# Causal convolution as four 32-wide matmuls on shifted copies, with row traffic on POOL and re-spaced halo tiles

**Profile.** The page is one execution under the profiler, slowest core; times in us unless marked ns, Lnnn a source line. Parts: engine busy times, 40 slices in busy tenths (PEclk is TensorE's granted clock), DMA queues, the critical chain, the costliest instruction groups (busy, mean ns, idle before and its releaser), DMA issues.

```text
span 1165.2 us, 24826 instructions; the slowest of 8 cores (1153.5 to 1165.2 us)
## 1 busy us (share of the span) xinstructions
PE 1038.2 (89%) x7432; PEld 525.4 (45%) x7432; DVE 725.9 (62%) x1223; ACT 680.3 (58%) x892; POOL 534.3 (46%) x621
## 2 busy tenths in 40 slices
PE   4889999898897979999989977669999999999982
PEld 1456454445454444645556442224444444444430
DVE  1454477677556858667956555646566667786454
ACT  1216567687756758777434466846776666762221
POOL 5336445355333434444746643403343544556654
PEclk9899999899989999999999997979999999999997
DMA  9997352444323353324354346875974666464622
GB/s 152 205 204 162 79 112 79 90 125 109 76 62 81 85 110 118 96 75 101 109 137 145 96 71 99 126 129 102 223 125 77 115 130 118 106 127 121 140 80 106
DMA packets 88880, 134.13 MB, mean 115 GB/s; under 512 B 15024, under 2 KB 40880, under 8 KB 88752
## 3 DMA queue, kind: packets, MB, share of 16 engines
q0 software_dynamic: 36880, 60.11, 33.2%
q1 hardware_dynamic: 51872, 72.45, 20.4%
HBM read 168.76 MB, written 8.45 MB: 152 GB/s over the span
## 4 chain that ended last, share of the span: by engine, by line
PE 66%; DMA 12%; DVE 9%; issue 5%; ACT 4%; POOL 2%; DVEq 1%; SPq 0%; ACTq 0%; POOLq 0%
PE p L612 21%; PE p L750 13%; PE p L740 8%; PE p L817 5%; DMA s_ACC<-rd 5%; PE pSS L778 4%; PE p L696 3%; DMA s_knks<-s_knks 3%; DVE s_RR L1092 3%; PE p L808 3%; DMA s_XT<-xT 2%; PE p L660 2%; DVE s_RR L1086 2%; PE pSS L626 2%; DMA rd<-s_rc 2%
## 5 line engine op out<-in xcount | busy, mean ns | idle before, releaser
L750 PE MATMUL p<-s_XT,s_wA 128*128 128x512 bf16 (+1 forms) x1088 | 257.9, 386 | 30.6 <-DMA s_XT<-xT 20.8
L1283 POOL TENSOR_TENSOR s_t<-s_knks,s_tabs 128x512 f32<-128x512 bf16 x120 | 151.5, 1269 | 106.4 <-DMA s_knks<-s_knks 95.2
L1291 POOL TENSOR_SCALAR_AFFINE_SELECT s_PP<-s_PP 128x512 bf16<-128x512 bf16 x96 | 71.6, 745 | 276.5 <-ACT s_PP L845 276.4
L750 PEld LDWEIGHTS p<-s_XT,s_wA 128*128 128x128 bf16 x1088 | 100.3, 100 | 168.1 <-issue 70.3
L1001 DVE SCALAR_TENSOR_TENSOR s_t<-p,s_cst,s_tabs 128x512 f32<-128x512 f32 x120 | 86.7, 734 | 118.6 <-ACT s_knks L929 112.5
L929 ACT ACTIVATE s_knks<-p,s_cst 128x512 bf16<-128x512 f32 x120 | 80.2, 672 | 131.5 <-PE p L750 109.7
L612 PE MATMUL p<-s_XT,s_wA 128*128 128x512 bf16 x624 | 146.6, 389 | 7.8 <-DVE s_knks L1104 7.8
L740 PE MATMUL p<-s_wA,s_XT 128*128 128x128 bf16 x1952 | 132.0, 228 | 7.3 <-DVE s_t L1001 6.1
L740 PEld LDWEIGHTS p<-s_wA,s_XT 128*128 128x128 bf16 x1952 | 123.4, 125 | 26.3 <-issue 24.1
L1012 DVE TENSOR_TENSOR s_KQV<-s_t 128x512 bf16<-128x512 f32 x120 | 101.7, 847 | 43.8 <-POOL s_t L1283 42.9
L845 ACT ACTIVATE s_PP<-pSS 128x1024 bf16<-128x1024 f32 x96 | 99.5, 1037 | 35.1 <-PE pSS L640 34.3
(11 more groups left out here) (124 smaller groups left out, 1758.3 us busy)
## 6 DMA issues: line engine op xcount, KB each, us to landing
s_tabs<-tab SPq DMA_DIRECT2D x126, 256.0 KB, 3.8
s_wA<-win POOLq DMA_DIRECT2D x117, 256.0 KB, 6.0
s_knks<-s_knks SPq DMA_DIRECT2D x232, 64.0 KB, 2.3
s_tabs<-win POOLq DMA_DIRECT2D x50, 256.0 KB, 5.6
s_XT<-xT POOLq DMA_DIRECT2D x7, 1024.0 KB, 54.5
s_ACC<-xres SPq DMA_DIRECT2D x10, 512.0 KB, 6.8
y<-s_ACC SPq DMA_DIRECT2D x10, 512.0 KB, 2.7
s_ACC<-rd SPq DMA_DIRECT2D x16, 256.0 KB
```

What stands on the lines that cost most here:

```text
L750: ins = pe.matmul(dst[:, 0:cols], lhsT=w[:, 128 * kc:128 * kc + 128], rhs=xcols(kc, lo, cols), start=(kc == 0), stop=(kc == 7))
L1283: pool.tensor_tensor(out=t2[i % NT2][:, 0:cols], in0=ks[i % NKN][:, 0:cols], in1=tab[e % NTAB][:, 512:512 + cols], op=ALU.mult).then_inc(s ...
L1291: pool.affine_select(out=p[:, :, 0, :], in_=p[:, :, 0, :], pattern=[[0, 4], [-1, 128]], base=0, channel_multiplier=1, compare_op=ALU.is_ge ...
```

**Starting point.**

- median of 3 runs: 1171.29 us (1167.57 to 1205.64)
- the profiled execution: 1166.74 us, span 1165.2 us
- PE / DVE / ACT / POOL busy: 89% / 62% / 58% / 46%
- PE in the chain that ended last: 66% of the span
- DMA, DVE in that chain: 12%, 9%
- mean granted TensorE clock: 0.961

**Reference program.**

```python
proj = x @ w_in[l] + b_in[l]
q, k, v, g_attn, u_lru, g_lru, gate_logits = jnp.split(proj, SPLIT_POINTS, axis=-1)
# branch A: rotary q/k, banded attention, groups (window, dilation) = (128,1), (512,4), (2048,16)
...
y_a = attn @ w_attn_proj[l]
# branch B
u = causal_depthwise_conv(u_lru, conv_w[l], conv_b[l])     # y_t = sum_j w[j] x_{t-3+j} + b, j = 0..3
h = rg_lru(u, lru_wr[l], lru_br[l], lru_wi[l], lru_bi[l], lru_lambda[l])
y_b = (h * jax.nn.silu(g_lru)) @ w_lru_proj[l]
gates = jax.nn.sigmoid(gate_logits).reshape(B, S, N_BRANCHES, D)
merged = gates[:, :, 0] * y_a + gates[:, :, 1] * y_b
out = merged @ w_out[l] + b_out[l]
x = layer_norm(DEEPNORM_ALPHA * x + out, ln_gain[l], ln_bias[l])
```

**Modification.** The conv no longer uses diagonals that DVE builds. SyncE copies the U tile into a tile U4 by four DMAs: group g of 32 channels goes to 128 partitions, as 32 channels by four shifts, 512 columns. PE then runs four matmuls of 128 rows by 32 columns, one a group, each writing 32 partitions of the bank, with stationary tiles TW loaded once. U4 is a single buffer. In the last loop DVE in place of ACT reads the conv's bank for the first 11 tiles. Halo tiles come every 3.6 slots rather than in pairs every 7.2, and the conv of a tile comes 4 slots after its `lru_in` (2 before), its gates 6 (4 before). Rows are loaded and stored by POOL's queue, and the last three rows have homes of their own. The streamed weights have 5 and 9 buffers rather than 6 and 10.

```diff
-    _a = UNIT_AT[2] + 2 + 72 * (_t // 2) // 10 + 2 * (_t % 2)
-    R_U[_a], R_C[_a + 2], R_G[_a + 4], R_X[_a + 5] = _t, _t, _t, _t
+    _a = UNIT_AT[2] + 2 + 36 * _t // 10
+    R_U[_a], R_4[_a + 1], R_C[_a + 4], R_G[_a + 6], R_X[_a + 7] = _t, _t, _t, _t, _t
     if _t % 2:
-        _q = next((n for n in (_a + 6, _a + 7) if n + 1 not in POINT), _a + 6)
-        R_Q[_q], R_S[_a + 8] = _t, _t
+        _q = next((n for n in (_a + 8, _a + 7) if n + 1 not in POINT), _a + 8)
+        R_Q[_q], R_S[_a + 9] = _t, _t
...
-NWA, NWB = 6, 10
+NWA, NWB = 5, 9
...
-        DG = sb("DG", [128, 512], BF16)[:]
+        TW = sb("TW", [128, 1024], BF16)[:]
+        U4 = sb("U4", [128, 2048], BF16)[:]
...
-        vb = [PPs[:, 2048 + 128 * i:2048 + 128 * i + 128] for i in range(2)]
+        vb = PPs[:, 2048:2176]
...
-        row = [ACC[:, 2048:3072], ACC[:, 3072:4096], QT[1].bitcast(F32), RR[:, 0:1024]]
-        home = lambda b: 3 if b == 15 else b % 3
+        row = [ACC[:, 2048:3072], ACC[:, 3072:4096], QT[1].bitcast(F32)] + [RR[:, 1024 * i:1024 * i + 1024] for i in range(3)]
+        home = lambda b: b % 3 if b < 13 else b - 10
...
+            def taps(t):
+                sp.wait_ge(s_u, t + 1)
+                sp.wait_ge(s_ub, t + 1)
+                if t:
+                    sp.wait_ge(s_cv, t)
+                for g in range(4):
+                    u = Us[t % 2][32 * g:32 * g + 32, UO - 3:UO - 3 + 512]
+                    shifted = bass.AP(u.tensor, u.offset, [list(u.ap[0]), [1, 4], [1, 512]])
+                    sp.dma_start(out=U4[:, 512 * g:512 * g + 512], in_=shifted).then_inc(d_u4, 16)
...
                     swap(ROPE_OF[n], SLOTS[n][4])
+                if n in R_4:
+                    taps(R_4[n])
...
-            for n in range(NS, NS + 17):
+            for i in range(32):
+                n = NS + i
+                taps(32 + i)
...
             def conv(t):
                 dst = take("cv:%d" % t)
-                pe.wait_ge(s_u, t + 1)
-                pe.wait_ge(s_ub, t + 1)
-                pe.wait_ge(s_dg, 4 * (t // 4 if t < 32 else t - 24) + 4)
-                for tap in range(4):
-                    ins = pe.matmul(dst[:, 0:512], lhsT=DG[:, 128 * tap:128 * tap + 128], rhs=Us[t % 2][:, UO - 3 + tap:UO - 3 + tap + 512],
-                                    start=(tap == 0), stop=(tap == 3))
+                if t == 0:
+                    pe.wait_ge(d_tw, 16)
+                pe.wait_ge(d_u4, 64 * t + 64)
+                at = 128 * channel(t)
+                for g in range(4):
+                    ins = pe.matmul(dst[32 * g:32 * g + 32, 0:512], lhsT=TW[:, at + 32 * g:at + 32 * g + 32],
+                                    rhs=U4[:, 512 * g:512 * g + 512], start=True, stop=True, skip_group_check=True)
                 ins.then_inc(s_cv, 1)
...
-                if 1 <= i < 33:
+                if LM < i < 33:
                     read_conv(t - 1)
...
-            def taps(g):
-                ch = g % 8
-                if g:
-                    dve.wait_ge(s_cv, 4 * g if g < 8 else 32 + g - 8)
-                for tap in range(4):
-                    dve.tensor_scalar(out=DG[:, 128 * tap:128 * tap + 128], in0=ident, scalar1=col(C_CW + ch * 4 + tap), scalar2=None,
-                                      op0=ALU.mult).then_inc(s_dg, 1)
+            def read_conv(t):
+                dve.wait_ge(s_cv, t + 1)
+                dve.wait_ge(s_gi, t - 1)
+                dve.wait_ge(s_ic, t - 1)
+                dve.tensor_scalar(out=Ct[t % 2], in0=bank("cv:%d" % t)[:, 0:512], scalar1=col(C_CB + channel(t)), scalar2=None,
+                                  op0=ALU.add).then_inc(s_c, 1)
...
+                if 1 <= i <= LM:
+                    read_conv(t - 1)
                 if i < 32:
                     head(t)
...
-                if 1 <= i < 32:
-                    taps(i + 8)
...
+            def load_row(b):
+                if 3 <= b < 13:
+                    pool.wait_ge(d_y[b % 3], 16 * (b // 3))
+                pool.dma_start(out=row[home(b)], in_=xres_d[b]).then_inc(d_row[home(b)], 16)
+
+            def store(b):
+                pool.dma_start(out=y_d[b], in_=row[home(b)]).then_inc(d_y[home(b)], 16)
```

More of the change, by code:

```diff
@@ L16 @@
 GROUP = {1: 0, 4: 1, 16: 2}
-C_BIN, C_CW, C_CB, C_BR, C_BI, C_LAM, C_FLAG, C_ONE, C_MHALF, NCST = 0, 72, 104, 112, 120, 128, 136, 137, 138, 140
-D_HBIN, D_HBR, D_HBI, D_HSC, D_SC1, D_FBU, D_TMP, D_FBK, NCST2 = 0, 36, 44, 52, 60, 68, 76, 92, 104
-B_ID, B_ONES, B_HONES, NCB = 0, 128, 192, 256
+C_BIN, C_CB, C_BR, C_BI, C_LAM, C_FLAG, C_ONE, C_MHALF, NCST = 0, 72, 80, 88, 96, 104, 105, 106, 108
+D_HBIN, D_HBR, D_HBI, D_HSC, D_SC1, D_FBU, D_FBK, NCST2 = 0, 36, 44, 52, 60, 68, 76, 88
+B_ONES, B_HONES, NCB = 0, 64, 128
 def dil(u):
@@ L87 @@
     _key = (_slot[0], _slot[1])
-    if _key not in WLAST and _key != ("v", 1):
+    if _key not in WLAST and _key not in (("v", 1), ("q", 1)):
         WORDER.append(_key)
@@ L112 @@
     SIN_AT.setdefault(ROPE_AT[TABS[_e - NTAB][2]] + 3, []).append(_e)
-R_U, R_C, R_G, R_X, R_Q, R_S = {}, {}, {}, {}, {}, {}
+R_U, R_4, R_C, R_G, R_X, R_Q, R_S = {}, {}, {}, {}, {}, {}, {}
 for _t in range(32):
-    _a = UNIT_AT[2] + 2 + 72 * (_t // 2) // 10 + 2 * (_t % 2)
-    R_U[_a], R_C[_a + 2], R_G[_a + 4], R_X[_a + 5] = _t, _t, _t, _t
+    _a = UNIT_AT[2] + 2 + 36 * _t // 10
+    R_U[_a], R_4[_a + 1], R_C[_a + 4], R_G[_a + 6], R_X[_a + 7] = _t, _t, _t, _t, _t
     if _t % 2:
-        _q = next((n for n in (_a + 6, _a + 7) if n + 1 not in POINT), _a + 6)
-        R_Q[_q], R_S[_a + 8] = _t, _t
+        _q = next((n for n in (_a + 8, _a + 7) if n + 1 not in POINT), _a + 8)
+        R_Q[_q], R_S[_a + 9] = _t, _t
 assert max(R_U) < UNIT_AT[9]
@@ L133 @@
         else:
-            FIN_G[_at], FIN_R[_at + 2], FIN_W[_at + 2], FIN_B[_at + 3], FIN_M[_at + 5] = _f, _f, _f, _f, _f
+            FIN_G[_at], FIN_R[_at + 2], FIN_W[_at + 2], FIN_B[_at + 3], FIN_M[_at + 6] = _f, _f, _f, _f, _f
 for _d in (FIN_G, FIN_R, FIN_W, FIN_B, FIN_M):
@@ L219, in build @@
     bd_d = dt("bd", [128, 1024])
+    tw_d = dt("tw", [128, 1024])
     wap_d = dt("wap", [4, 128, 1024])
@@ L249, in build @@
         KQV = f32("KQV", 10240)
-        PPs = f32("PP", 3 * 512 + 512 + 256)
+        PPs = f32("PP", 3 * 512 + 512 + 128)
         knks = f32("knks", 1536)
@@ L273, in build @@
         wa = [bf(wA[:, 512 * i:512 * i + 512]) for i in range(NWA)]
-        wb = [wa[i] for i in (3, 4, 5, 0, 1, 2)] + [bf(tabs[:, 512 * i:512 * i + 512]) for i in range(4)]
+        wb = [wa[i] for i in (3, 4, 0, 1, 2)] + [bf(tabs[:, 512 * i:512 * i + 512]) for i in range(4)]
         wu = [AGv[:, 3, 1024 * i:1024 * i + 1024] for i in range(2)]
@@ L304, in build @@
         col2 = lambda c: cst2[:, c:c + 1]
-        ident = CB[:, B_ID:B_ID + 128]
         ones64 = CB[:, B_ONES:B_ONES + 64]
@@ L358, in build @@
         d_v1 = sem("d_v1")
+        d_q1 = sem("d_q1")
+        d_u4 = sem("d_u4")
+        d_tw = sem("d_tw")
         d_wa = [sem("d_wa%d" % i) for i in range(NWA)]
@@ L363, in build @@
         d_sin = [sem("d_sin%d" % i) for i in range(NTAB)]
-        d_vb = [sem("d_vb%d" % i) for i in range(2)]
+        d_vb = sem("d_vb")
         d_ks = [sem("d_ks%d" % i) for i in range(NKN)]
@@ L372, in build @@
         d_bc = [sem("d_bc%d" % i) for i in range(3)]
-        d_row = [sem("d_row%d" % i) for i in range(4)]
-        d_y = [sem("d_y%d" % i) for i in range(4)]
+        d_row = [sem("d_row%d" % i) for i in range(6)]
+        d_y = [sem("d_y%d" % i) for i in range(6)]
         s_const = sem("s_const")
@@ L399, in build @@
         s_us = sem("s_us")
-        s_dg = sem("s_dg")
         s_cv = sem("s_cv")
@@ L429, in build @@
         s_xb = sem("s_xb")
+        s_xl = sem("s_xl")
         s_ys = sem("s_ys")
@@ L484, in load_vb @@
                 at_b = 128 * (4 * GROUP[dil(u)] + u // 3)
-                if u >= 2:
-                    sp.wait_ge(s_vk, VS[u - 2])
-                sp.dma_start(out=vb[u % 2], in_=vb_d[:, at_b:at_b + 128]).then_inc(d_vb[u % 2], 16)
+                if u >= 1:
+                    sp.wait_ge(s_vk, VS[u - 1])
+                sp.dma_start(out=vb, in_=vb_d[:, at_b:at_b + 128]).then_inc(d_vb, 16)
             def load_cos(e):
@@ L523, in spread @@
                 sp.dma_start(out=ACC[:, 2048 + 512 * q:2560 + 512 * q], in_=rd_d[f].unsqueeze(1).to_broadcast([2, 64, 512])).then_inc(d_fb[q], 16)
+            def taps(t):
[7 more added lines that the diff above has]
+                    sp.dma_start(out=U4[:, 512 * g:512 * g + 512], in_=shifted).then_inc(d_u4, 16)
+            sp.wait_ge(d_xa[1], 16)
             load_cos(0)
@@ L527, in sp_program @@
             load_vb(0)
-            load_vb(1)
             sp.wait_ge(d_xa[3], 16)
@@ L541, in sp_program @@
                     load_sin(e)
-                for u in range(2, 12):
-                    if n == UNIT_AT[u] - 1:
+                for u in range(1, 12):
+                    if n == UNIT_AT[u]:
                         load_vb(u)
```

(90 more changed lines are left out.)

**Estimate beforehand.** PE was taken to bound the kernel where the change acts. Gains of 15 (halo matmuls), 18 (own matmuls) and 12 (diagonal waits), less 11 (copy waits) and 3 (swaps), take 31 us off 1171: 1140 us, range 1116 to 1173.

**Outcome.** Change in run time: +7.7%.

The changed kernel takes 1261.45 us (1256.89 to 1265.32, 4 runs) against 1172.2 us of the kernel before: ratio 1.077, 95% interval 1.072 to 1.083. It is slower by 90 us. One of the four runs behind 1172.2 us, the one of 1205.64 us, fell in a slower state of the chip, and all ratios here compare runs outside that state. The profiled execution took 1262.23 us, with a span of 1260.7 us; mean granted clock 0.922 (0.961 before).

The account below looks back on a forecast made before the run.

Parts of the forecast that it names:

- Narrow matmuls side by side: Conv of each tile: four new matmuls take 0.25 us, not 0.88 us, freeing 0.63 us for each of 64 tiles.
- The waits for DVE's diagonals: Where PE waits 15.9 us for diagonals: these waits end, with some slow clock; 12 of the 16 us counted as gain.
- The wait for the copy: First 11 iterations of the last loop, between read of u and next conv: 1 us each; copy lands in 3 to 5 us.
- clock coming back with the diagonal waits: Behind diagonal waits, eight matmuls took 3.62 against 1.89 us; some slow clock ends, within the 12 us counted.
- Rows by POOL: Row loads and stores moved to POOL's queue: taken as neutral, no term in the sum.
- The attention stage: Halo tiles' matmuls there: 15 of 20 us counted as gain, since PE also waits for others.
- 3 us for swaps: Partner swaps queued behind the copies cost another 3 us.
- The strongest way to the other side: Copies collide with weight streams: own tiles wait 64 us, swaps stall attention 15 us; about 1205 us; slower by over 2%: 0.09.

**Why the prediction was wrong.**

The forecast was 31 us off the time, to 1140 us; the kernel took 1261.45 us, 90 us more than the kernel before.

**The main cause.** In the last loop the copy of U into the four-shift tile stands alone between ACT's read of u and the conv of the next iteration. PE waits there 96.7 us in 25 waits. With the own tiles' copies left out the kernel took 1182.6 us, ratio 1.016 to the kernel before in place of 1.077, which is 72 us. With all copies made but PE not waiting for them it took 1197.3 us, ratio 1.028. So about 57 us are the wait for the copy with what follows from it, and at most 15 us are what the copies cost everything else. The 18 us that are left are the other stretches together: about 16 us more behind the last own tile, where the rows go through POOL, about 15 us more ahead of the first own tile, and 15 us less between them.

**Narrow matmuls side by side: the mechanism was right, the size too large.** The prediction took 0.25 us for four 128x32 matmuls in place of 0.88 us. They hold PE 0.33 us, and an undisturbed iteration fell from 12.75 to 12.32 us, 0.43 us in place of 0.63 us. The Trainium skill, "TensorE: Matmul & The Clock Gate", under "Measured speedup vs the span model", gives 2.38 times for three tiles of 32 columns; the trace here has 0.88 over 0.33, or 2.7 times, for four, so the two agree that the overlap is short of complete.

**The waits for DVE's diagonals: right that they would go.** They were 15.9 us, and no such wait is left. Without copies the stretch from the first to the last own tile went from 338.5 to 323.2 us: 15.3 us gained, against the 30 us that the prediction counted for it (18 for the matmuls, 12 for the waits). A wait for streamed weights of 14.5 us that the kernel before didn't have there is where at least part of the rest went.

**The wait for the copy: this is the step that failed.** The prediction charged 1 us for each of the first 11 iterations of the last loop, and nothing for the other 21. PE waited 73.0 us in those 11 (6.6 us each) and 23.7 us in the other 21. The prediction took 3 to 5 us for the copy to land, but set no chain of times beside the iteration. The chain can be read: ACT finished U at 720.50 us, four DMAs were issued one after the other until 723.17 us (2.5 us; the prediction had no term for issue), and the last landed in time for a conv at 728.28 us. In the last loop each of the four took 5.3 us to land at the median, 10.4 us at most, against 2.8 us in the attention stage. From the u matmuls' start the chain is about 1.8 us of matmuls (3.6 us at half clock), 0.7 us of ACT, 2.5 us of issue and 5.3 us of landing, 10.3 us or more. Up to the next wait the first iterations had 4.5 to 7 us of PE's work to put beside it (4.5 us from 701.81 to 706.28 us). Even the later ones, of 12.3 us, waited now and then. With one copy of the four kept, so 0.6 us of issue, the kernel took 1203.7 us and PE's wait was 45.6 us, and that one transfer still landed in 5.3 us at the median: a single transfer on that path is still too long.

The Trainium skill, "DMA: Bandwidth & Descriptors", under "Anatomy of one DMA — SWDGE (gpsimd) path", fits a DMA as 2.0 us and the bytes over 436e3 a microsecond. By that page 128 KB would take an estimated 2.3 us. The fit is of POOL's path, and SyncE issued these copies; their shortest landing was 2.5 us and the median in the last loop 5.3 us, so beside a weight stream the measurement decides.

**The waits breed a slow clock.** From 690 to 800 us the granted clock was 0.74 (0.88 in about the same stretch with own copies left out), and eight matmuls behind a wait of 9.5 us took 3.59 us at a granted clock of 0.50 (1.2 GHz), where they take 1.9 us at 2.4 GHz. The next U is late by the difference, and with it the next copy. The prediction counted clock coming back with the diagonal waits, and didn't see that a longer wait at the same place takes more of it.

**Rows by POOL: taken as neutral, and they cost 18 us.** On the kernel before, that part alone gave 1182.7 us, ratio 1.016, which is also the 16.7 us by which the end of the changed kernel is longer. POOL waits 10.3 us for stores to land ahead of loads and starts the last merged tile 8 us later (PE waits 9.7 us for it, before 0.7 us); and the span ends 12.3 us behind POOL's last store, 2.9 us behind SyncE's. With the last store alone given back to SyncE it took 1173.5 us.

**The attention stage: a gain of 15 us less 3 us for swaps was counted, and it lost 14 us.** Own tiles began at 693.0 us in place of 678.7 us. The first halo tile was already 6 us late (DVE's first write of U at 124.3 us in place of 118.1 us). With no copies at all own tiles still began at 690.1 us and the kernel took 1179.8 us, so the halo copies aren't the reason. Nor did the swaps take longer to land: 2.3 us at the median, as before. The 6 us of the start can be read from the traces: PE begins the same eight matmuls at 84.1 us before and 84.6 us after, and then, with one bias tile in place of two, DVE waits 7.5 us for the second bias load, and PE behind it 7.7 us where it waited 2.0 us before. No run gave the second tile back, so this is read and not tried. For the other 8 us the five weight buffers in place of six and the spacing of halo tiles are left, and weren't run one by one: this part stays open.

**The strongest way to the other side** was named in the prediction as copies that collide with the weight streams, so that each own tile waits 2 us, and swaps that stall attention, together 1205 us. A copy that isn't there in time was the right place to look, and the price was too low: an own tile waited 3.0 us on average (96.7 us over 32). That the collision is the reason isn't shown. What the copies did to the rest of the kernel is at most 15 us; what the weight streams did to the landing of the copies was not measured apart.

**What to carry to other kernels.**

Before an on-chip DMA is put between two engines in a loop, write down the chain from the producer's start to the consumer (matmuls, eviction, every issue in turn, landing under the load of that stretch, not of the whole span) and set it beside the work that the consumer's engine has in between; here 10 us or more stood beside 4.5 to 7 us. If the chain is longer, shorter matmuls don't help. Running the consumer an iteration later, with a buffer more, would give the chain room; no run here tried it. An engine that computes on the path to the end should not also wait for stores to land, nor issue the last one. When a change takes a buffer away to make room, look in the trace for the engine that waits for its next load: one bias tile in place of two cost about 6 us here.

**What the runs showed that was not expected.**

- A program whose last transfer was POOL's ended 12.3 us behind the issue of it (kernel before with rows by POOL; 12.2 us in the changed kernel, from 1248.5 to 1260.7 us), though that store landed after 2.9 us in the changed kernel. With SyncE issuing the last store and POOL the others it was 6.4 us, and with SyncE issuing all rows 2.9 us. What runs in that time no row shows.
- Issuing a copy costs SyncE 0.6 us (4 in 2.49 us), and a store of a row 0.33 us. Four issues in a row put the last one nearly 2 us behind the first.
- A DMA of 128 KB landed no sooner when the three others of its tile were left out: 5.3 us at the median either way in the last loop.
